# Paged attention in page halves, value pages loaded ahead, and the first output products of the even layer begun at its end

## The diff under test

The 16 units are taken in another order: the later half of the pages of four sequences, then the earlier half, then the next four sequences. Weights, their transposes and the products with the values follow after every four units, for half of the pages. 15 of the first group's value pages are loaded during `attention_steps`, where its operands are no longer needed, the rest at the start of `decode_attention`; the second group's come in as places get free, eight of them into places of their own. The rows of the output projection's weights go where the key pages were, behind the last key loads. The first four of the eight 128-row pieces are split at the end of `decode_attention`, and the products of the first two for the first token tile are formed there; `norm1_stage` goes on with the third.

```diff
-                load_pages(sp, table, cache_k, n // 2, PAGES // 2 * (n % 2), PAGES // 2, kp[:, n], k_in[n])
-            load_pages(sp, table, cache_v, 0, 0, PAGES, vp0, v_in0)
+                load_pages(sp, table, cache_k, n, PAGES // 2, PAGES // 2, kp[:, n], k_in[n])
+            load_pages(sp, table, cache_v, 0, 0, PAGES, vp[0], v_in0)
...
             for j in range(2):
                 sp.wait_ge(kt_out[j], 16 * 3 * PAIRS // 2)
+            load_first_pages(sp, table, cache_v, vp, 0, SLOTS_FREE[0], v_early)
+            for p in range(PAIRS - 1):
+                sp.wait_ge(z_full, 2 * (NT + 1) * (p + 1))
+                load_first_pages(sp, table, cache_v, vp, SLOTS_FREE[p], SLOTS_FREE[p + 1], v_early)
             sp.wait_ge(v_out, 48)
...
-def decode_attention(nc, d, const, biasR, biasR_in, mixT, qS, kS, v, table, kp, k_in, vp, v_in, wo_in):
+HALF_PAGES = PAGES // 2
+PAGE_ORDER = list(range(HALF_PAGES, PAGES)) + list(range(HALF_PAGES))
+SLOTS = [18, 19, 20, 0, 1, 9, 2, 3, 10, 11, 4, 5, 12, 13, 14, 6, 7, 8, 15, 16, 17, 21, 22, 23]
+SLOTS_FREE = (3, 6, 10, 15)
+PAGE_LIST = [(bb, j) for j0 in (HALF_PAGES, 0) for bb in range(1, B // 2) for j in range(j0, j0 + HALF_PAGES)]
+SLOT_OF = dict(zip(PAGE_LIST, SLOTS))
+
+
+def page_place(vp, g, bb, j):
+
+    n = PAGE_ORDER.index(j)
+    if g == 1:
+        if n < 2:
+            return vp[2][:, 2 * bb + n:2 * bb + n + 1, :]
+        j = PAGE_ORDER[n - 2]
+    i = j if bb == 0 else SLOT_OF[bb, j]
+    return vp[0 if bb == 0 else 1][:, i:i + 1, :]
+
...
+def load_first_pages(eng, table, cache, vp, n0, n1, sems):
+
+    for bb, j in PAGE_LIST[n0:n1]:
+        load_pages(eng, table, cache, bb, j, 1, page_place(vp, 0, bb, j), sems[0 if j >= HALF_PAGES else 1])
...
-    units = [(b, f) for b in range(B) for f in range(2)]
...
+    halves = [(g, f) for g in range(G) for f in (1, 0)]
...
-        wo_a = s.over("kT", "wo_a", [P, KD // 2, D], F32)
+        woh, wol, mh = first_wo(s.place["kT"], s.place["qB"])
...
             for u, (b, f) in enumerate(units[KS:], KS):
                 sp.wait_ge(z_full, u - KS + 1)
                 load_pages(sp, table, cache_k, b, HALF * f, HALF, kp[:, u % KS], k_in[u % KS])
-            sp.wait_ge(z_full, 2 * B)
-            for j in range(2):
-                sp.dma_start(wo_a[:, 2 * j:2 * j + 2, :], d["w_out_a"].rearrange("l (k p) c -> p (l k) c", p=P)[:, 2 * j:2 * j + 2, :]).then_inc(wo_in[j], 16)
+            for j in range(KD // 2):
+                sp.wait_ge(z_full, 2 * B - KS + 1 + j)
+                sp.dma_start(wo_raw[:, 2 * j:2 * j + 2, :], d["w_out_a"].rearrange("l (k p) c -> p (l k) c", p=P)[:, 2 * j:2 * j + 2, :]).then_inc(wo_in[j], 16)
 
         @block.gpsimd
         def _(pool):
             pool.memset(qB[:, :, :, :], 0.0).then_inc(q_zero, 1)
             cache_v = d["cache_sb_v"].rearrange("l n p h c -> (l n) p (h c)")
-            for bb in range(1, BG):
-                load_pages(pool, table, cache_v, bb, 0, PAGES, vp[bb], v_first)
-            for j in range(0, PAGES, 2):
-                pool.wait_ge(o_full, j + 2)
+            load_first_pages(pool, table, cache_v, vp, SLOTS_FREE[-1], len(PAGE_LIST), (v_first, v_first))
+            for n in range(0, PAGES, 2):
+                if n:
+                    pool.wait_ge(o_full, n)
                 for bb in range(BG):
-                    load_pages(pool, table, cache_v, BG + bb, j, 2, vp[bb][:, j:j + 2], v_last)
+                    for j in PAGE_ORDER[n:n + 2]:
+                        load_pages(pool, table, cache_v, BG + bb, j, 1, page_place(vp, 1, bb, j), v_last[n // HALF])
 
...
+            def turn_weights(m):
+                g, f = halves[m]
+                pe.wait_ge(a_done, m + 1)
+                if f == 1:
...
+                    pe.wait_ge(t_done, 3 * (m // 2) + 2 * (m % 2))
+                for j in range(HALF):
+                    last = pe.transpose(by_sequence(ps[:, 6, P * j:P * (j + 1)]), a[:, P * (HALF * f + j):P * (HALF * f + j + 1)], const[:, C_ID:C_ID + P])
+                last.then_inc(t_full, 1)
+
+            def output(m):
+                g, f = halves[m]
+                pe.wait_ge(t_done, 3 * g + 2 + m % 2)
+                if f == 1:
+                    if g >= 1:
...
-                    pe.matmul(ps[32 * bb:32 * (bb + 1), 7, :], aN[S0:R8, 32 * bb:32 * (bb + 1)], v[S0:R8, NT, :], start=True, stop=False)
-                if g == 0:
-                    pe.wait_ge(v_in, 16 * PAGES)
-                    pe.wait_ge(v_first, 16 * PAGES * (BG - 1))
+                        pe.wait_ge(v_early[1], 16 * (SLOTS_FREE[-1] - HALF * (BG - 1)))
+                        pe.wait_ge(v_first, 16 * (len(PAGE_LIST) - SLOTS_FREE[-1]))
                 else:
-                    pe.wait_ge(v_last, 16 * PAGES * BG)
-                for j in range(PAGES):
+                    pe.wait_ge(v_last[m % 2], 16 * HALF * BG)
+                for j in range(HALF * f, HALF * (f + 1)):
                     for bb in range(BG):
-                        last = pe.matmul(ps[32 * bb:32 * (bb + 1), 7, :], aT[:, j, 32 * bb:32 * (bb + 1)], vp[bb][:, j, :], start=False, stop=(j == PAGES - 1))
+                        last = pe.matmul(ps[32 * bb:32 * (bb + 1), 7, :], aT[:, j, 32 * bb:32 * (bb + 1)], page_place(vp, g, bb, j)[:, 0, :], start=False, stop=(j == HALF - 1))
                     last.then_inc(o_full, 1)
 
...
-                if u == 2 * BG + 1:
-                    turn_weights(0)
-                elif u == 2 * BG + 2:
-                    output(0)
-                elif u == 2 * BG + 4:
+                if u >= BG + 2 and u % BG == 2:
+                    turn_weights(u // BG - 1)
+                elif u >= BG + 2 and u % BG == 3:
+                    output(u // BG - 1)
+                if u == 3 * BG:
                     turn_output(0)
-            turn_weights(1)
-            output(1)
+            def product(k):
+                pe.wait_ge(wol_set, k + 1)
+                if k == 0:
+                    pe.wait_ge(ml_set, 1)
+                    pe.wait_ge(sig_done, 4)
+                for half in range(2):
+                    out, c = ps[:, half, :], slice(BANK * half, BANK * (half + 1))
+                    pe.matmul(out, mh[:, k, :], woh[:, k, c], start=(k == 0), stop=False)
+                    pe.matmul(out, mh[:, k, :], wol[:, k, c], start=False, stop=False)
+                    pe.matmul(out, tok(mixl[:, k, :], 0), woh[:, k, c], start=False, stop=False)
+
+            turn_weights(3)
+            output(3)
+            product(0)
             turn_output(1)
+            product(1)
...
+            def positive(m):
+                act.wait_ge(z_full, BG * (m + 1))
+                if m == 0:
                     act.wait_ge(bias_set, 1)
-                else:
-                    act.wait_ge(a_done, g)
-                z = ps[:, 0:2, :].rearrange("p a n -> p (a n)")
-                act.activation(pos[:, 0:PAST], z, ACT.Sigmoid, bias=biasR[:, 0:1])
-                act.activation(neg[:, 0:PAST], z, ACT.Sigmoid, bias=biasR[:, 1:2], scale=-1.0)
...
+            def negative(m):
+                dst, z = pages_of(m, neg)
+                last = act.activation(dst, z, ACT.Sigmoid, bias=biasR[:, 1:2], scale=-1.0)
...
+                    last = act.activation(neg[:, PAST:LK], zn[:, :], ACT.Sigmoid, bias=biasR[:, 1:2], scale=-1.0)
+                last.then_inc(sig_done, 1)
+
+            def copy_weights(m):
+                g, f = halves[m]
+                if f == 1:
...
+                    act.wait_ge(o_full, PAGES * g)
+                act.wait_ge(t_full, 3 * g + 2 + m % 2)
+                act.activation(aT[:, HALF * f:HALF * (f + 1), :], ps[:, 6, :].rearrange("p (j r) -> p j r", r=P), ACT.Copy).then_inc(t_done, 1)
 
             for u in range(2 * B):
-                copy_keys(u)
-                if u == 2 * BG:
-                    weights(0)
-                elif u == 2 * BG + 2:
-                    copy_weights(0)
-            weights(1)
-            copy_weights(1)
+                copy_key(u, 1)
+                if u >= BG + 1 and u % BG == 1:
+                    positive(u // BG - 1)
+                copy_key(u, 3)
+                if u >= BG + 1 and u % BG == 1:
+                    negative(u // BG - 1)
+                if u >= BG + 3 and u % BG == 3:
+                    copy_weights(u // BG - 1)
+            def high_weights(k):
+                if k % 2 == 0:
+                    act.wait_ge(wo_in[k // 2], 16)
+                if k == 0:
+                    act.wait_ge(o_full, PAGES + 2)
+                act.activation(woh[:, k, :], wo_raw[:, k, :], ACT.Copy).then_inc(woh_set, 1)
+
+            positive(3)
+            negative(3)
+            act.activation(mh[:, :, :], mixT[:, :, META:META + P], ACT.Copy).then_inc(mh_set, 1)
+            high_weights(0)
+            high_weights(1)
+            copy_weights(3)
+            high_weights(2)
+            high_weights(3)
...
+            def products(m):
+                c = span_of(m)
```

(178 more changed lines are left out.)

67 lines of the change are left out of this document (29 added, 38 removed).

## The computation

```python
def sb_block(q, k, v, bias, q_pos, k_pos):
    z = jnp.einsum('bqhd,bkhd->bhqk', q.astype(F32), k.astype(F32)) * (DH_A ** -0.5)
    z = z + bias.astype(F32)[None, :, None, None]
    mask = k_pos[None, :] < q_pos[:, None]
    lneg = jnp.where(mask, jax.nn.log_sigmoid(-z), 0.0)
    tail = lax.cumsum(lneg, axis=3, reverse=True) - lneg
    a = jnp.where(mask, jnp.exp(jax.nn.log_sigmoid(z) + tail), 0.0)
    return jnp.einsum('bhqk,bkhd->bqhd', a, v.astype(F32))
...
    k_past = cache_sb_k[ie][page_table].reshape(Bs, past, H_A, DH_A)   # 8 pages of 128 tokens each
    v_past = cache_sb_v[ie][page_table].reshape(Bs, past, H_A, DH_A)
...
    mixed = jnp.concatenate([o_a * jax.nn.silu(g_a), o_b * jax.nn.silu(g_b)], axis=-1)
    return mixed @ w_out, ...                                          # w_out is 1024 x 1024
```

## Where the time went without the edit

| what | value |
|---|---|
| median of three runs (lowest, highest) | 2106.52 us (2103.53, 2111.4) |
| the profiled execution: its own time, its span | 2107.62 us, 2106.0 us |
| TensorE busy in the span, mean granted clock | 93%, 0.97 of full speed |
| first work of `decode_attention` on TensorE (page transposes) | 542.86 us |
| last score product of `decode_attention` ends | 637.76 us |
| first weight transpose of the second group | 644.12 us |
| its output products with the value pages: first start, last start | 655.84, 664.51 us |
| first product of `norm1_stage` | 672.53 us |

### Its profile

One profiled execution on the slowest core, in us unless ns is written; L12 is line 12 of the kernel. 1 busy time (PEld: TensorE's weight loads), 2 busy tenths in 40 slices (PEclk: granted clock), 3 DMA queues, 4 the chain that ended last, 5 costly groups with the idle time before them and its releaser, 6 DMA issues. The chain is left out here.

```text
span 2106.0 us, 28437 instructions
## 1 busy us (share of the span) xinstructions
PE 1951.3 (93%) x11417; PEld 1615.4 (77%) x11417; DVE 1121.0 (53%) x1834; ACT 676.9 (32%) x1201; POOL 116.8 (6%) x191
## 2 busy tenths in 40 slices
PE   7999998787776989999999899999999999979998
PEld 6999996555443869999999896687688679546886
DVE  5431114888433434544434557847857865875542
ACT  5111113777322223322222332332232242243221
POOL 0000000000211000000000001200100110100000
PEclk9999998999897999999999999999999999989999
DMA  5111113100566314675677424553552652766552
GB/s 162 50 46 51 51 42 125 39 1 1 208 214 230 101 49 87 129 130 124 138 133 239 166 82 170 192 185 125 205 197 101 223 182 81 259 220 221 161 170 80
DMA packets 173791, 282.67 MB, mean 134 GB/s; under 512 B 14811, under 2 KB 109871, under 8 KB 172546
## 3 DMA queue, kind: packets, MB, share of 16 engines
q1 hardware_dynamic: 145965, 179.53, 30.3%
q0 software_dynamic: 27552, 100.80, 13.5%
q10 hardware_dynamic: 144, 0.52, 0.1%
HBM read 185.70 MB, written 95.31 MB: 133 GB/s over the span
## 5 line engine op out<-in xcount | busy, mean ns | idle before, releaser
L1500 PE MATMUL pre_ps<-x_xh,pre_wh 128*128 128x358 f32 (+1 forms) x792 | 259.7, 328 | 6.7 <-DVE pre_wl L1630 6.7
L1501 PE MATMUL pre_ps<-norm_xl,pre_wh 128*128 128x358 f32 (+1 forms) x792 | 258.2, 326 | 0.0
L1502 PE MATMUL pre_ps<-x_xh,pre_wl 128*128 128x358 f32 (+1 forms) x792 | 257.5, 325 | 0.0
L1500 PEld LDWEIGHTS pre_ps<-x_xh,pre_wh 128*128 128x128 f32 x792 | 149.3, 189 | 8.2 <-DVE pre_wl L1630 7.2
L1502 PEld LDWEIGHTS pre_ps<-x_xh,pre_wl 128*128 128x128 f32 x792 | 149.4, 189 | 0.0
L1501 PEld LDWEIGHTS pre_ps<-norm_xl,pre_wh 128*128 128x128 f32 x792 | 149.3, 188 | 0.0
L364 PE MATMUL proj_ps<-x_xe,proj_wh 128*128 128x368 f32 x432 | 144.2, 334 | 0.0
L366 PE MATMUL proj_ps<-x_xe,proj_wl 128*128 128x368 f32 x432 | 142.9, 331 | 0.0
L365 PE MATMUL proj_ps<-lo_xl,proj_wh 128*128 128x368 f32 x432 | 142.5, 330 | 0.0
L1996 PE MATMUL head_ps<-head_ch,all_hwh 128*128 128x358 f32 (+1 forms) x384 | 125.3, 326 | 1.1 <-issue 0.8
L1997 PE MATMUL head_ps<-head_cl,all_hwh 128*128 128x358 f32 (+1 forms) x384 | 125.2, 326 | 0.0
(11 more groups left out here) (465 smaller groups left out, 4315.4 us busy)
## 6 DMA issues: line engine op xcount, KB each, us to landing
head_Cs<-in_state_C POOLq DMA_DIRECT2D x20, 1024.0 KB, 8.9
out_C_s<-head_Cs POOLq DMA_DIRECT2D x19, 1024.0 KB, 5.0
x_xnT<-in_cache_sb_k SPq DMA_DIRECT2D x64, 256.0 KB, 3.1
all_w<-in_w_in_c SPq DMA_DIRECT2D x32, 512.0 KB, 9.6
all_w<-in_w_in_a SPq DMA_DIRECT2D x24, 512.0 KB, 3.9
paged_vp<-in_cache_sb_v POOLq DMA_DIRECT2D x48, 256.0 KB, 4.5
head_Cs_top<-in_state_C POOLq DMA_DIRECT2D x12, 1024.0 KB, 8.9
out_C_s<-head_Cs_top POOLq DMA_DIRECT2D x12, 1024.0 KB, 4.8
```

What stands on the lines that cost most here:

```text
L1500: pe.matmul(out, wh[:, t % 2, k, :], xh[:, k, c0:c1], start=(k == 0), stop=False)
L1501: pe.matmul(out, wh[:, t % 2, k, :], xl[:, k, c0:c1], start=False, stop=False)
L1502: last = pe.matmul(out, wl[:, t % 2, k, :], xh[:, k, c0:c1], start=False, stop=(k == KD - 1))
```

## Measured

Faster: a run takes 1.6% less time than it did.

| what | before | after |
|---|---|---|
| median time (lowest to highest, 4 runs each) | 2107.9 us (2103.53 to 2111.4) | 2072.85 us (2072.18 to 2073.91) |
| ratio, 95% interval | | 0.9836 [0.9819, 0.9853] |
| the profiled execution: its own time, its span | 2107.62 us, 2106.0 us | 2073.36 us, 2071.5 us |
| TensorE busy in the span, mean granted clock | 93%, 0.97 | 94%, 0.98 |

What follows compares the result with a forecast made beforehand. TensorE was taken to be bound by latency, not its work, where the change acts. From 2106.5 us, minus 22 behind the last score, minus 4 in the middle, plus 2 later: 2082.5, predicted as 2083 us, within 2073 to 2096.

Steps and rivals of the forecast that it cites:

- Behind the last score: From the last score product through the first twelve projection products: 17 to 18 us instead of 39.9, about 22 us saved.
- half of the value products: After the last score's weights, transposes and copy: value products for half the keys, pages already there, 4 to 7 us.
- the twelve projection products: First products of the output projection, following at once because splits run meanwhile on ScalarE and VectorE: about 5 us.
- The weights of the last half: After the last score: running product over 512 columns (1.2 us), half-size sigmoids and multiplication, 3.4 us in place of 6.36.
- In the middle: Ahead of the last score: waits for key pages (3.70 us) and VectorE's copies (5.87 us) shrink; 4 us net gain.
- The rival: Second group's value loads starve key units, last eight waiting 3 to 4 us each: some 28 us, 2108 us; slower 0.04.
- The 2 us that later stages were to give back: Stages after the changed one may lose 2 us of the gain.

## Looking back

### Why the prediction was right in kind and too small in size

The forecast was 2083 us, faster by 24 us; the kernel took 2072.85 us, faster by 35, at the lower edge of the range of 2073 to 2096 (0.15 us below it). The main cause of the outcome is that TensorE's waits in the sample attention went away, and with them its low clock. The stage from the first page transpose to the second token tile's first product fell from 143.1 to 104.6 us: 26.8 us of that is less idle time, 11.8 us is the same work at a higher clock. With one part of the change undone at a time, the time rose by 19.9 us (weights by whole groups again), by 9.6 us (splits and first projection products in the next block again) and by 8.5 us (no value pages loaded ahead): 38 us, about the whole.

**Behind the last score: right, 4 us too small.** The forecast put 17 to 18 us there in place of 39.9 (34.8 up to the projection's first product and 5.1 for the first twelve), a gain of 22; it measured 13.94, a gain of 25.9. Its terms add up to 15.1 to 18.1 us, so the 17 to 18 take the value products near the upper end of their 4 to 7 us. Two terms were mis-sized: half of the value products, 3.57 us where 4 to 7 were put, and the twelve projection products, 3.49 us (four transposes among them) where 5 were put. They had been sized between the two clock levels or at the low one; without the waits they ran at the high one. The granted clock between the last score and the next block's first product was 0.68 before and 1.00 after. A third term came out near its size for another reason. The weights of the last half were booked as 3.4 us of idle time; in the change they are formed while TensorE multiplies the half before, 4.48 us of work (627.29 to 631.77) that the forecast had not booked there. The order of the pieces counted, and not only their halved size: when these products were moved ahead of the last scores, the 3.43 us of idle time came, the value products behind it took 5.27 us, and the kernel 2080.39 us, 7.5 us more.

**In the middle: the step that failed.** The prediction took 4 us there, since "the transfers, at 260 GB/s there, stay nearly as many", and gave the early loads no price of their own. The profiled executions show 13.3 us, 8.5 of them less idle time and 4.8 the clock; this stretch scatters by some 3 us, and with the further executions of the same code the gain is 7.4 to 13.6 us, 10.9 between the means. The amount was right: rate times length is 23.8 MB before and 25.2 MB after. The step from amount to time failed. 260 GB/s was the mean of 45 us and no limit. Within it lay a stretch in which the transfers were the limit, and slack behind it; the kernel before from 560 to 578 and from 578 to 605 us, and two of TensorE's waits in the first of these (columns: length; busy time of TensorE, of its weight loads, of VectorE, ScalarE and GpSimd; granted clock; busy share of the DMA engines; GB/s):

```profile
560.00:578.00 18.00, 9.30 (x62) 6.10 (x63) 2.90 (x5) 2.39 (x4) 5.61 (x11) 0.82 1.03 381
578.00:605.00 27.00, 20.37 (x144) 12.38 (x142) 10.52 (x14) 8.40 (x14) 0.00 (x0) 0.80 0.59 180
```

```profile
563.31 1.09 PE L935 MATMUL dec_ps<-all_const,x_xnT 128*128 128x128 f32 x8 [3.62 <-DMA x_xnT<-in_cache_sb_k]
...
569.49 1.09 PE L935 MATMUL dec_ps<-all_const,x_xnT 128*128 128x128 f32 x8 [0.99 <-DMA x_xnT<-in_cache_sb_k]
```

TensorE was busy for 9.30 of the 18 us and waited 8.3 us for key pages, with the DMA engines full at 381 GB/s; in the 27 us behind, they were busy for 0.59 of the time at 180 GB/s. The changed kernel in the same stretch, and in the 22 us ahead of its last score:

```profile
560.00:578.00 18.00, 12.37 (x103) 7.60 (x105) 6.01 (x10) 5.81 (x12) 3.22 (x6) 0.91 0.98 343
605.50:627.29 21.79, 19.59 (x157) 11.05 (x161) 9.53 (x20) 7.21 (x14) 5.90 (x11) 0.92 1.04 391
```

The 15 pages (3.75 MB) that the change loads during the prompt's attention leave the crowded stretch, and the rest is pulled closer together, up to 391 GB/s; in the last 22 us TensorE no longer waits for a key page (the last such wait, 2.80 us, ends at 605.47). With these pages loaded in the stage again the time rose by 8.5 us, in the profiled execution all of it ahead of the last score (90.74 us against 81.64). What is left of the middle's gain without them, 94.90 or 92.07 less 90.74, is 1.3 to 4.2 us, about the 4 that the prediction took. The Trainium skill, "DMA: Bandwidth & Descriptors", section "Measured (HBM→SBUF, 128 partitions, SWDGE, issued from GpSimd)", gives 341 GB/s for 1 MB and 425 GB/s for 16 MB in one go, for a core whose neighbour is idle; the 343 to 391 GB/s here, with pages of 256 KB from two queues, lie between these two.

**The rival, and what comes later.** The forecast's way to the other side, key loads starved by the second group's values, did not come: TensorE's waits for key pages fell from 10.6 to 7.5 us. The 2 us that later stages were to give back were 1.3 us.

**The clock.** That waiting lowers it was shown by itself, in one place: with the splits left to the next block the first twelve projection products took 5.26 us behind a wait of 5.94 us, and 2.86 us when TensorE was given idle transposes in that wait. A first trial of this kind, in the kernel before, left waits of 0.7 to 3.6 us between the filler's pieces, and the granted clock stayed low (0.63), so it shows nothing about what a full filling would give. The Trainium skill, "TensorE: Matmul & The Clock Gate", section "What's actually happening", says that the clock has two levels, 1.2 and 2.4 GHz, and depends on how busy TensorE has been; the trace agrees, with products of 0.43 and 0.23 us apart.

### What to carry to other kernels

A wait of TensorE can cost more than its own length, since the work behind it may run at the lower clock: here 26.8 us less idle time came with 11.8 us from the clock, so size the work behind a removed wait at the high level. Where a serial chain stands behind the last piece of a stage, cut the data so that the piece before still has TensorE work left, and put that work behind the last piece: here halving alone left 3.43 us open, the order closed it. Read the transfer rate in short stretches, not as the mean of a stage: a full stretch inside it is worth emptying into an idle stage, even where the mean looks harmless.

### What the runs showed that was not expected

The three parts of the change undone one at a time add up to 38.0 us, against 35.05 us for the whole: within the scatter they hardly overlap, though all act within 143 us. And the stretch ahead of the last score, where key loads and TensorE chase each other, scatters by some 3 us between executions of the same code (81.32 to 84.69 us), so a single profile could not have resolved a difference of that size there.
